# Expert keys of a two-layer decoder trunk copied in DRAM into the order of the expert pass, and four staging tiles for the GELU results

**Trace summary.** One profiled execution on the slowest core, in us unless ns is written; L12 is line 12 of the kernel. 1 busy time (PEld: TensorE's weight loads), 2 busy tenths in 40 slices (PEclk: granted clock), 3 DMA queues, 4 the chain that ended last, 5 costly groups with the idle time before them and its releaser, 6 DMA issues. The chain is left out here.

```text
span 3929.2 us, 67836 instructions
## 1 busy us (share of the span) xinstructions
PE 3602.2 (92%) x26536; PEld 3447.4 (88%) x26536; DVE 2876.0 (73%) x5547; ACT 1578.0 (40%) x2912; POOL 1392.2 (35%) x873
## 2 busy tenths in 40 slices
PE   7996889989997999999999978998999899899998
PEld 7984778988997899999989956898899889899998
DVE  6455655899986646888964388589998765688886
ACT  4221323335664533333333254323556454333333
POOL 0000001366656654333520000135666565433331
PEclk9998899999998999999999979999999899999999
DMA  7521135279999988999963242527899999899995
GB/s 224 181 70 49 48 110 100 61 218 274 295 267 327 323 275 297 386 360 378 361 229 97 76 117 72 109 64 208 278 298 268 330 323 288 300 385 377 386 374 199
DMA packets 616319, 921.56 MB, mean 235 GB/s; under 512 B 68057, under 2 KB 516178, under 8 KB 595522
## 3 DMA queue, kind: packets, MB, share of 16 engines
q1 hardware_dynamic: 460948, 564.03, 45.3%
q0 software_dynamic: 78336, 285.25, 20.2%
q10 hardware_dynamic: 76718, 67.96, 6.2%
HBM read 801.10 MB, written 111.56 MB: 232 GB/s over the span
## 5 line engine op out<-in xcount | busy, mean ns | idle before, releaser
L3081 PE MATMUL ps<-h_parts,u_parts 128*128 128x384 f32 x6144 | 1151.9, 345 | 55.9 <-POOL u_parts L2423 28.7
L3081 PEld LDWEIGHTS ps<-h_parts,u_parts 128*128 128x128 f32 x6144 | 1096.6, 194 | 64.7 <-POOL u_parts L2423 40.9
L2423 POOL TENSOR_TENSOR u_parts<-u_turned,u_parts 128x1024 fp32r<-128x1024 f32 x256 | 613.4, 2397 | 526.7 <-ACT u_parts L2418 524.8
L3529 PE MATMUL ps<-w_parts,v_parts 128*128 128x384 f32 x4080 | 729.6, 336 | 13.7 <-DVE w_parts L3321 13.7
L3529 PEld LDWEIGHTS ps<-w_parts,v_parts 128*128 128x128 f32 x4080 | 711.8, 189 | 15.0 <-DVE v_parts L3298 14.8
L3330 POOL DMA_INDIRECT row_places<-in_peer_v_dram,row_index x256 | 392.7, 1534 | 615.3 <-DVE row_sums L3344 573.0
L2418 ACT CAST u_parts<-u_turned 128x1024 fp32r<-128x1024 f32 x256 | 269.2, 1051 | 353.4 <-DVE u_turned L2410 353.1
L2410 DVE STREAM_TRANSPOSE u_turned<-u_rows 128x1024 f32<-128x1024 f32 x256 | 317.2, 1239 | 101.4 <-POOL u_parts L2423 61.7
L3529 PE MATMUL ps<-first_w,first_v 128*128 128x384 f32 x2064 | 373.4, 335 | 6.7 <-PEq L2982 6.1
L3529 PEld LDWEIGHTS ps<-first_w,first_v 128*128 128x128 f32 x2064 | 360.4, 188 | 7.6 <-issue 6.7
L3344 DVE SCALAR_TENSOR_TENSOR row_sums<-row_places,row_hidden,row_sums 128x1024 f32<-128x1024 f32 x252 | 322.0, 1278 | 15.8 <-DMA row_places<-in_peer_v_dram,row_index 14.5
(11 more groups left out here) (680 smaller groups left out, 5660.3 us busy)
## 6 DMA issues: line engine op xcount, KB each, us to landing
u_rows<-in_peer_v_dram SPq DMA_DIRECT2D x86, 1024.0 KB, 11.4
u_rows<-in_peer_u_dram ACTq DMA_DIRECT2D x512, 128.0 KB
u_rows<-in_peer_u_dram SPq DMA_DIRECT2D x512, 128.0 KB
hidden_tiles<-hidden SPq DMA_DIRECT2D x256, 192.0 KB, 5.3
gate_matrices<-h SPq DMA_DIRECT2D x48, 1024.0 KB, 10.5
gates<-gate_matrices SPq DMA_DIRECT2D x32, 1536.0 KB, 10.6
u_turned<-hidden_tiles SPq DMA_DIRECT2D x256, 192.0 KB, 8.8
v_rows<-in_peer_v_dram SPq DMA_DIRECT2D x42, 1024.0 KB, 10.7
```

What stands on the lines that cost most here:

```text
L2423: s.nc.gpsimd.tensor_tensor(q.uTs[:, (n + 1) % 3, 1], q.uT[:, n % 2], q.uTs[:, (n + 1) % 3, 0].bitcast(F32), ALU.subtract).then_inc(q.u_re ...
L3081: ins = mm(ps[:, n % 2, 0:TD], q.uTs[:, (n + 1) % 3, wp, k, :], q.hs[:, xp, k, 0:TD], start=k == 0 and (wp, xp) == (0, 0), stop=k == DT - ...
L3529: ins = nc.tensor.matmul(ps[:, o, 0:TD], q.vs[n % 3][:, vp, o * P:(o + 1) * P], q.ws[n % 3][:, wp, 0:TD], start=n == 0 and (vp, wp) == (0, ...
```

**Old kernel.**

- median of 3 runs: 3923.66 us (3923.0 to 3926.55)
- profiled execution: 3931.1 us, span 3929.2 us
- mean granted TensorE clock: 0.958
- TensorE matmul / weight load busy: 92% / 88% of the span
- VectorE / ScalarE / GpSimd busy: 73% / 40% / 35%
- DMA: 921.56 MB in 616,319 packets, mean 235 GB/s
- u loads: 512 issues by ScalarE and 512 by SyncE, 128 KB each
- GELU stores: 256 issues of 192 KB, median 5.3 us to landing

**Reference program.**

```python
def _peer(h, w_q, keys, u_tab, v_tab):
    ...
    def block(xb):
        q = (xb @ w_q).astype(f32).reshape(P_BLOCK, P_HEADS, 2, P_DKEY // 2)
        s = jnp.einsum('thcd,hckd->thck', q, keys.astype(f32))
        s_top, i_top = lax.top_k(s, P_TOPK)
        ...
        best, pos = lax.top_k(cand.reshape(P_BLOCK, P_HEADS, P_TOPK * P_TOPK), P_TOPK)
        experts = jnp.take_along_axis(cand_idx.reshape(P_BLOCK, P_HEADS, P_TOPK * P_TOPK), pos, axis=-1)
        gate = jax.nn.softmax(best, axis=-1)
        u = jnp.take(u_tab, experts, axis=0)
        act = jax.nn.gelu(jnp.einsum('thkd,td->thk', u, xb).astype(f32))
        vv = jnp.take(v_tab, experts, axis=0).astype(f32)
        return jnp.einsum('thk,thkd->td', gate * act, vv)
```

**Modification.** u of each layer is copied from DRAM to DRAM into a new tensor, `u_by_pairs`, in which the data of one pair and one partition lie together in 8 KB. The copy is 128 DMAs a layer of 512 KB each (pieces of 1 KB), issued by SyncE in the mixers and in the start of the expert layer: in layer 0 two behind each of 13 weight blocks of the projection, 20 in the mLSTM, 10 in the head norm behind it, 54 in the RWKV chunks and 18 in the expert start; in layer 1 three behind each of 14 weight blocks, six behind each of 8 loads in HGRN2 and 38 in the expert start. A pair is then loaded by two DMAs of 512 KB, one by SyncE and one by ScalarE, and every sixteenth pair waits for its quarter of the copy. The GELU results get four tiles; the two new ones lie in `s.sel`, which the second layer fills anew. Four semaphores of other stages are used again.

```diff
@@ even_projection: loads(sp, b)
             if -(-(17 + 7 * j // 2) // 4) == b:
                 e.side.load(sp, j)
+        s.relay.lay(sp, 2)
...
+MLSTM_LAID, CHUNKS_LAID, HGRN_LAID = 20, 54, 6
...
@@ mlstm_prompt, SyncE
+            s.relay.lay(sp, MLSTM_LAID)
             sp.wait_ge(s.ml_carried.sem, s.ml_carried.at(TT))
...
@@ rwkv_chunks
+        @block.sync
+        def _(sp):
+            s.relay.lay(sp, CHUNKS_LAID)
...
@@ turn_u
     if n % TJ == 0:
-        dve.wait_ge(q.u_loaded[slot].sem, q.u_loaded[slot].at(128 * (pair // 2 + 1)))
+        dve.wait_ge(q.u_loaded[slot].sem, q.u_loaded[slot].at(32 * (pair // 2 + 1)))
...
+RANGES, RANGE = 4, 16
+
+
+class Relay:
+
+
+    def __init__(self, s):
+        self.s, self.layer, self.next = s, 0, 0
+        self.laid, self.full = s.peer.hid_loaded, []
+        self.pairs = s.nc.dram_tensor("u_by_pairs", [NK // TJ, P, 4, TJ, 256], F32).ap()
+
+    def lay(self, sp, count):
+        s = self.s
+        if not self.next:
+            self.full = [sem.at(16 * 32) for sem in self.laid]
+        src = s.io["peer_u"][self.layer].rearrange("(b p a j) (c f) -> a c p b j f", b=4, p=32, j=TJ, c=4)
+        dst = self.pairs.rearrange("a (c p) b j f -> a c p b j f", c=4)
+        for _ in range(count):
+            part, rest = self.next // 32, self.next % 32
+            c, b, j = rest // (4 * TJ), rest // TJ % 4, rest % TJ
+            these = slice(RANGE * part, RANGE * part + RANGE)
+            sp.dma_start(dst[these, c, :, b, j, :], src[these, c, :, b, j, :]).then_inc(self.laid[part].sem, 16)
+            self.next += 1
+
+    def wait(self, eng, pair):
+        part = pair // RANGE
+        eng.wait_ge(self.laid[part].sem, self.full[part])
...
 def load_u(s, q, eng, layer, pair, half):
-    u_dram = s.io["peer_u"][layer].rearrange("(b p a j) (c f) -> a c p b j f", b=4, p=32, j=TJ, c=4)
-    slot = pair % 2
-    for j in range(TJ):
-        for c in (2 * half, 2 * half + 1):
-            eng.dma_start(q.u[32 * c:32 * c + 32, slot, :, j, :], u_dram[pair, c][:, :, j]).then_inc(
-                q.u_loaded[slot].sem, 16)
+    slot, rows = pair % 2, slice(64 * half, 64 * half + 64)
+    if pair % RANGE == 0:
+        s.relay.wait(eng, pair)
+    eng.dma_start(q.u[rows, slot].rearrange("p b j f -> p (b j f)"),
+                  s.relay.pairs[pair].rearrange("p b j f -> p (b j f)")[rows]).then_inc(q.u_loaded[slot].sem, 16)
...
@@ peer_start, SyncE
                 if k in (8, 10):
                     load_u(s, q, sp, layer, (k - 8) // 2, 0)
+                if k > 3:
+                    s.relay.lay(sp, (32 * RANGES - s.relay.next) // (HC - k))
...
@@ peer_hidden
     def gelu(act, n):
         act.wait_ge(q.hidden_sum.sem, q.hidden_sum.at(n + 1))
-        if n >= 2:
-            act.wait_ge(q.hid_stored[n % 2].sem, q.hid_stored[n % 2].at(16 * (n // 2)))
-        nc.scalar.activation(q.hid[:, n % 2, :], ps[:, n % 2, 0:TD], ACT.Gelu_apprx_tanh).then_inc(q.gelu_ready.sem, 1)
+        if n >= HIDS:
+            act.wait_ge(q.hid_stored[n % HIDS].sem, q.hid_stored[n % HIDS].at(16 * (n // HIDS)))
+        nc.scalar.activation(q.hid[n % HIDS], ps[:, n % 2, 0:TD], ACT.Gelu_apprx_tanh).then_inc(q.gelu_ready.sem, 1)
...
             def store_hidden(n):
                 sp.wait_ge(q.gelu_ready.sem, q.gelu_ready.at(n + 1))
-                sp.dma_start(s.hid_dram[n], q.hid[:, n % 2, :]).then_inc(q.hid_stored[n % 2].sem, 16)
+                sp.dma_start(s.hid_dram[n], q.hid[n % HIDS]).then_inc(q.hid_stored[n % HIDS].sem, 16)
...
+HIDS = 4
...
@@ peer
-            q.hid = whole("hidden", [P, 2, TD])
+            hidden, beside = whole("hidden", [P, 2, TD]), s.sel[:].rearrange("p a b -> p (a b)")
+            q.hid = [hidden[:, 0, :], hidden[:, 1, :], beside[:, 0:TD], beside[:, TD:2 * TD]]
...
@@ odd_projection
+    def laid(sp, b):
+        if b >= 2:
+            s.relay.lay(sp, 3)
+
-    split_stage(s, s.proj, groups, True, ahead, cleared, dve_later=masked, scaled_here=True)
+    split_stage(s, s.proj, groups, True, ahead, cleared, dve_later=masked, scaled_here=True, sp_each=laid)
...
@@ hgrn_prompt, SyncE
             for i in range(o.mods.count):
                 o.mods.load(sp, i)
+                s.relay.lay(sp, HGRN_LAID)
...
@@ lora_loads, ahead of the head norm
         sp.dma_start(e.lora[:, 2, :], s.io["rwkv_g2"][0]).then_inc(s.loaded.sem, 16)
+        s.relay.lay(sp, 10)
```

More of the change, by code:

```diff
@@ L2424, in low_u, with close @@
                               ALU.subtract).then_inc(q.u_ready.sem, 1)
-def load_u(s, q, eng, layer, pair, half):
-    u_dram = s.io["peer_u"][layer].rearrange("(b p a j) (c f) -> a c p b j f", b=4, p=32, j=TJ, c=4)
-    slot = pair % 2
-    for j in range(TJ):
-        for c in (2 * half, 2 * half + 1):
-            eng.dma_start(q.u[32 * c:32 * c + 32, slot, :, j, :], u_dram[pair, c][:, :, j]).then_inc(
-                q.u_loaded[slot].sem, 16)
+RANGES, RANGE = 4, 16
[19 more added lines that the diff above has]
+        eng.wait_ge(self.laid[part].sem, self.full[part])
+    def close(self):
+        assert self.next == 32 * RANGES
+        for sem in self.laid:
+            sem.close(16 * 32)
+        self.layer, self.next = self.layer + 1, 0
+def load_u(s, q, eng, layer, pair, half):
+    slot, rows = pair % 2, slice(64 * half, 64 * half + 64)
[3 more added lines that the diff above has]
+                  s.relay.pairs[pair].rearrange("p b j f -> p (b j f)")[rows]).then_inc(q.u_loaded[slot].sem, 16)
 def high_q(s, q, act, i):
@@ L2745, in peer_hidden @@
     eq4 = lambda ap: ap.rearrange("p h (k a) -> p h k a", a=TOPK)
+    s.relay.close()
     gbuf = q.gbuf.rearrange("p (o a j t) -> p o a j t", o=2, t=GT, j=GJ)
@@ L3240, in _ @@
             for n in range(1, 4):
-                sp.wait_ge(q.hid_stored[n % 2].sem, q.hid_stored[n % 2].at(16 * (n // 2 + 1)))
+                sp.wait_ge(q.hid_stored[n].sem, q.hid_stored[n].at(16))
                 load_hidden(s, q, sp, n)
-            for i in range(2):
-                sp.wait_ge(q.hid_stored[i].sem, q.hid_stored[i].at(16 * NK // 2))
+            for i in range(HIDS):
+                sp.wait_ge(q.hid_stored[i].sem, q.hid_stored[i].at(16 * NK // HIDS))
     assert quad_unit[QUADS - 1] < NK - 6
@@ L3254, in peer_hidden @@
         sem.close(n)
+    for i in range(HIDS):
+        q.hid_stored[i].close(16 * NK // HIDS)
     q.sc_loaded[0].close(16)
@@ L3265, in peer_hidden @@
         q.ss_stored[i].close(32)
-        q.u_loaded[i].close(128 * NK // TJ // 2)
-        q.hid_stored[i].close(16 * NK // 2)
+        q.u_loaded[i].close(32 * NK // TJ // 2)
         q.gates_stored[i].close(16 * QUADS // 8)
@@ L3663, in cleared @@
         block_masks(s, pool, o.bd, [2 * n for n in LEVELS[1:]])
+        s.pool_chain.link(pool, nc.gpsimd.affine_select(
+            out=s.sel[:], in_=s.ones[:].unsqueeze(1).to_broadcast([P, 8, P]), pattern=[[1, 8], [0, P]], base=0,
+            channel_multiplier=-1, compare_op=ALU.is_equal, fill=0.0))
     def masked(dve):
@@ L4331, in build @@
         q.u_loaded = [Signal(s, f"u_loaded{i}") for i in range(2)]
-        q.hid_stored = [Signal(s, f"hid_stored{i}") for i in range(2)]
+        q.hid_stored = [Signal(s, f"hid_stored{i}") for i in range(2)] + s.state_loaded[0:2]
         q.gates_stored = [Signal(s, f"gates_stored{i}") for i in range(2)]
@@ L4336, in build @@
         q.hid_loaded = [Signal(s, f"hid_loaded{i}") for i in range(4)]
+        s.relay = Relay(s)
         even_layer(s, Buffers(s.bufs.arena))
```

**Forecast.** The prediction took TensorE's 126 us idle in the expert passes, behind ScalarE's and VectorE's waits and nearly full DMA engines, as the prize; -63 - 15 + 35 = -43 us gave 3,880 us, between 3,815 and 3,950.

**Outcome.** New time over old: 1.0272, so slower.

| | before | after |
|---|---|---|
| median | 3923.33 us (3913.84 to 3926.55) | 4034.6 us (4032.05 to 4040.93) |
| profiled span | 3929.2 us | 4039.0 us |
| mean granted TensorE clock | 0.958 | 0.948 |

The change makes the kernel slower: ratio 1.0272, 95% interval 1.0249 to 1.0294, about 111 us.

The account below looks back on a forecast made before the run.

Parts of the forecast that it names:

- Larger pieces lighten the DMA engines: Expert passes: u loads fall from 1,024 issues to 256, pieces grow from 1 KB to 8 KB, relieving almost full DMA engines.
- Stores and gathers land sooner, and half of TensorE's 126 us of idle time goes: Two expert passes: lighter DMA engines let stores and gathers land sooner; half of TensorE's 126 us idle goes, 63 us.
- With four GELU tiles most of the 62 us goes: First expert pass: ScalarE loses 62 us because a GELU tile is not stored yet; four tiles remove most of it.
- The copies cost 35 us, in the odd projection and the expert start: Second layer: 42 copies between the odd projection's weight loads, 38 in the expert start; 35 us charged for lateness.
- Steadier work raises the clock: Expert passes: steadier work raises the granted clock a little above its 0.95, saving 15 us more.
- the 78 us forecast: Expert passes: the forecast gain, made of 63 us of TensorE's idle time and 15 us from the clock.

**Why the prediction was wrong.**

**The main cause.** The prediction forecast a faster kernel; it became 111 us slower. About 63 us of it (29.5 and 33.1) lie in the two expert passes and come from the form of the new loads: 8 KB pieces in DMAs that each write only 64 partitions. About 40 us lie in the RWKV chunks and come from the 54 copies that fill the DMA engines there and hold up TensorE's own instructions. Each part was isolated: with 1 KB pieces out of the same copy the passes took 724.8 and 722.5 us, instead of 764.2 and 758.9 us, and the chunks stayed at 158 us; without the copies the chunks came back to 117 us and the passes stayed at 765 and 766 us. Against the terms of the forecast: TensorE's idle time in the two passes, of which 63 us were to go, rose from 126 to 168 us; the clock, which was to give 15 us, cost about 21 us; the copies, charged with 35 us in the second layer, cost nothing there and 40 us in the first.

**"Larger pieces lighten the DMA engines."** This step failed. A 1 KB piece had taken 57 ns on ScalarE's queue, 456 ns for 8 KB; an 8 KB piece of the change took 554 ns. ScalarE's queue, which carries half of u, in the first pass before and after (packets, MB, share of 16 engines):

```profile
q10 hardware_dynamic: 35712, 32.52, 15.6%
```

```profile
q10 hardware_dynamic: 4960, 32.51, 18.1%
```

The DMA share of the first pass went from 0.89 to 0.90 while the rate fell from 274 to 263 GB/s. It isn't that a large piece must be dear: loaded by one DMA into all 128 partitions, an 8 KB piece took 356 ns, the DMA share fell to 0.82 and the passes took 707.0 and 708.2 us, 28 and 18 us less than before. The Trainium skill, page "SBUF — State Buffer", section "Door 1: The DMA port swizzle", says that partitions 0 to 63 reach only eight of the 16 ports by which DMAs get to the memory, and no more than 0 to 31 do. The runs with 8 KB pieces agree in so far as the first pass took 707 us with 128 partitions a DMA and 748 and 764 us with 32 and 64. They don't show it alone: 1 KB pieces into 32 partitions were not slowed in the same measure (59 ns, and 725 us for the pass). Piece size and spread over the partitions seem to act together; how, no run shows.

**"Stores and gathers land sooner, and half of TensorE's 126 us of idle time goes."** The prediction followed TensorE's idle time back to two waits, ScalarE's for GELU stores and VectorE's for gathered rows, and took both to shrink. The second grew: the rows landed later (mean over the 144 gathers of the first pass 7.71 us instead of 6.78 us from the end of the issuing instruction), and VectorE waited 137.7 us for them instead of 102.3 us, while its busy time stayed at 562 us: 35 us more waiting for 29.5 us more pass. The stores landed no sooner either (median 5.4 us before, 6.5 and 5.2 us now for the two pairs of tiles). VectorE's instructions follow one another, so a late row delays the turning of u behind it. The waits pass on from there: ScalarE's for the turned u rose from 176.4 to 315.7 us, TensorE's for the one-hots that ScalarE weighs from 15.6 to 38.9 us. Across the runs the first pass follows VectorE's waits for rows and u together: 95 us of them in the pass of 707 us (8 KB pieces into 128 partitions), 123 in that of 735 (before), 143 in that of 748 (32 partitions), 161 in that of 764 (the change) and 243 in that of 833 (16); only the pass of 725 us (1 KB pieces out of the copy), with 125, is out of this order, by 2 us. That VectorE sets the pace is read from these waits; no run changed one of them alone. TensorE's idle time, which the prediction used as the prize, is by this reading only where that delay ends up.

**"With four GELU tiles most of the 62 us goes."** It did (4.1 us are left), but it was no limit. The tiles alone brought 4 and 7 us in the passes, and the kernel took 0.9965 of the time before (0.995 to 0.9979).

**"The copies cost 35 us, in the odd projection and the expert start."** The size came close to the 40 us measured, but by chance: the place was wrong. Those two stages of the second layer lost nothing at DMA shares of 0.74 and 0.87: 170 and 132 us, as before. The time of a copy's packet, estimated at 62 ns, was 51 ns in the odd projection, 63 ns in the expert start and 59 ns in the chunks. The sum had no term for the 128 copies of the first layer, 54 of them in the chunks, where the DMA engines had been idle. In the chunks TensorE runs mostly 64x64 matmuls, over 3,600 in 117 us, and its instructions come by DMA: the whole trace has 211 packets of 16 KB on the queue q8, for 54,168 instructions of TensorE, 257 a packet. The queues of the first 100 us of the chunks after (packets, MB, share of 16 engines; the share can pass 100% in this view):

```profile
q1 hardware_dynamic: 28472, 28.28, 102.0%
q8 instruction: 15, 0.25, 1.0%
```

and before, over 117 us:

```profile
q8 instruction: 28, 0.46, 1.7%
```

Before, an instruction packet came about every 4 us (28 in 117 us); under the copies one every 7 us (15 in 100 us). TensorE stood still 13 times for over 0.4 us in these 100 us, 29 us in all (before: 6 times, 3 us). Eleven of the 13, 28 us of it, ended 1.2 to 1.5 us after an instruction packet had landed, and from the end of one to the end of the next TensorE ran 256 instructions, once 512: they lie at the steps from one packet to the next. For nearly all of this time the profile names nothing that TensorE waited for ("issue", 28.5 us in all; the largest of its other waits in the chunks is 3.5 us for VectorE). TensorE's costliest waits in the chunks, after:

```profile
PE ps L1926 <- issue: 15.0, 7, 4.0
PE ps L2032 <- issue: 4.8, 1, 4.8
PE ps L2013 <- issue: 3.8, 1, 3.8
```

Two rows of the timeline (start, length, engine, and in brackets the idle time before and what ended it) show one such standstill:

```profile
441.16 3.04 PEld L1926 LDWEIGHTS ps<-arena 64*64 64x64 f32 x57 [3.50 <-issue]
441.16 3.18 PE L1926 MATMUL ps<-arena 64*64 64x64 f32 x57 [3.37 <-issue]
```

The rest of the 40 us is clock. While the copies ran it was granted at 0.78 to 0.88 (means over about 20 us of its two levels, 1.2 and 2.4 GHz): it fell to the lower level six times, each time in or right behind a standstill. In the 60 us behind the copies, where TensorE hardly stood still, it was 1.00. The same matmuls kept TensorE busy 124.35 us instead of 111.00 us. Half the copies at once cost 18.4 us in the chunks; the same half, each issued when the one before had landed, cost 2.4 us. The Trainium skill, page "Runtime: NRT & Kernel Launch", section "Instruction fetch mechanics", says that instructions come in 16 KiB blocks over a DMA queue of the sequencer and that the cost is mostly hidden. The trace agrees on the blocks, and on the cost while the DMA engines are free; with full engines the measurement decides, 28 us of standstill in 100 us.

**"Steadier work raises the clock."** The granted clock of the passes fell from 0.95 and 0.96 to 0.94, and the same matmuls kept TensorE busy 678 us a pass instead of 668 and 667 us. Where the loads were really lighter, with 128 partitions a DMA, the clock was 0.97 and TensorE busy 662 and 661 us.

**What the idea was worth.** With all 128 partitions in one DMA the passes gave 45 us back (27.7 and 17.6), the copies in the chunks took 38 us, and the kernel came out at 3928.27 us against 3928.86 us, ratio 1.0 (0.9988 to 1.0013). Even then the gain in the passes is less than the 78 us forecast. What stays open: how piece size, the partitions of a DMA and its size share the loss, since with 8 KB pieces a DMA into fewer partitions was also smaller, and the one into 128 had one issuer instead of two; and 7 of the 110 us, which lie in small pieces between the stages.

**What to carry to other kernels.**

A load's price is what its packets take in the trace, not its count of descriptors: before a layout is changed for larger pieces, look at a load of the same piece size in the same profile, and at how many partitions it writes at once. Here the 8 KB pieces of v, loaded into 128 partitions at a time, took 325 to 330 ns before the change; those of u, into 64, took 554 ns. In a stage where an engine runs many short instructions, idle DMA engines are not free room, as its instruction blocks come by them: 54 copies cost 40 us in the chunks (28 blocks in 117 us before) and 27 issued one at a time 2.4 us, while 42 cost nothing in the odd projection (10 blocks in 170 us). Idle time of the busiest engine is no prize by itself: follow its waits from engine to engine to where they begin, here the landing of gathered rows, and ask what the change does to that.

**What the hardware showed beyond that.**

- 42 copies from DRAM to DRAM, put between weight loads, raised the DMA share of a projection from 0.32 to 0.74 and cost it nothing (170 us).
- At the same size of 8 KB a packet into SBUF took from 356 ns (128 partitions a DMA) to 677 ns (16); with 32 partitions it took less (496 ns) than with 64 (554 ns).
- With the 8 KB pieces of the change in flight, the mean landing of the gathered rows in the first pass went from 6.78 us to 7.71 us, while their own packets took no longer (191 and 187 ns).
- Where TensorE waited for its instructions, a packet of 16 KB took no longer (1.04 us, before 1.13 us); it only came later. TensorE started again 1.2 to 1.5 us after it had landed.
